# A tenth unit in the weight ring of a mixture-of-experts stage, and another home for an expert's finished rows

**Profile.** One profiled execution on the slowest core, in us unless ns is written; L12 is line 12 of the kernel. 1 busy time (PEld: TensorE's weight loads), 2 busy tenths in 40 slices (PEclk: granted clock), 3 DMA queues, 4 the chain that ended last, 5 costly groups with the idle time before them and its releaser, 6 DMA issues.

```text
span 1775.2 us, 21958 instructions
## 1 busy us (share of the span) xinstructions
PE 1589.4 (90%) x7916; PEld 996.6 (56%) x7917; DVE 676.9 (38%) x851; ACT 602.9 (34%) x860; POOL 178.4 (10%) x121
## 2 busy tenths in 40 slices
PE   4998999999997898987779999768999998899876
PEld 2754778887883584433336665224666543688322
DVE  0133456674104333010046564005665300788102
ACT  1103434443005421111145554114555311677111
POOL 0002029994002000000000000000000000000000
PEclk8988989999998598996789999878999999999875
DMA  9777077876546046999997667999676799999996
GB/s 349 264 242 262 1 248 251 280 248 191 207 150 237 24 168 219 372 371 375 369 370 261 230 226 253 375 371 329 234 255 204 257 371 372 348 370 341 356 373 229
DMA packets 350235, 486.04 MB, mean 274 GB/s; under 512 B 16614, under 2 KB 303928, under 8 KB 349881
## 3 DMA queue, kind: packets, MB, share of 16 engines
q1 hardware_dynamic: 330994, 436.14, 71.6%
q0 software_dynamic: 10368, 37.75, 6.0%
q10 hardware_dynamic: 8775, 10.77, 1.8%
HBM read 482.47 MB, written 5.27 MB: 275 GB/s over the span
## 4 chain that ended last, share of the span: by engine, by line
PE 63%; SPq 21%; DMA 4%; issue 4%; DVE 4%; ACT 3%; ACTq 1%; POOL 0%; DVEq 0%; PEldq 0%
SPq L554 14%; SPq L548 8%; PE ps L764 6%; PE ps L1145 5%; PE ps L755 5%; PE ps L1136 5%; PE ps L1137 4%; PE ps L1138 4%; PE ps L1187 3%; PE ps L1177 3%; PE ps L939 2%; PE ps L941 2%; PE ps L940 2%; PE ps L1179 2%; PE ps L1178 2%
## 5 line engine op out<-in xcount | busy, mean ns | idle before, releaser
L1145 PE MATMUL ps<-ring,ada_bg 128*32 128x512 f32 (+1 forms) x1120 | 201.9, 690 | 45.7 <-DMA ring<-in_moe_w_up 33.3
L1980 DVE TENSOR_TENSOR w_lo<-ring,w_hi 128x2048 fp32r<-128x2048 f32 x90 | 205.8, 2291 | 80.4 <-ACT w_hi L1533 80.4
L1995 DVE TENSOR_TENSOR ada_bg<-ps,g_silu 128x64 f32<-128x64 f32 (+1 forms) x98 | 23.9, 244 | 490.4 <-ACT g_silu L1550 490.4
L1533 ACT ACTIVATE w_hi<-ring 128x2048 fp32r<-128x2048 f32 x90 | 171.7, 1913 | 43.1 <-PE ps L1138 43.1
L1162 PEld LDWEIGHTS ps<-k_fold,ada_bg 128*128 128x128 f32 x784 | 110.7, 215 | 79.3 <-issue 59.7
L1541 ACT ACTIVATE ada_bg<-ps 128x512 f32<-128x512 f32 x98 | 57.8, 590 | 263.4 <-PE ps L1145 263.4
L1136 PE MATMUL ps<-w_hi,x_hi 128*128 128x512 f32 x336 | 136.9, 407 | 6.7 <-DVE w_lo L1980 6.7
L1137 PE MATMUL ps<-w_hi,x_lo 128*128 128x512 f32 x336 | 133.1, 396 | 0.0
L1138 PE MATMUL ps<-w_lo,x_hi 128*128 128x512 f32 x336 | 132.9, 396 | 0.0
L1187 PE MATMUL ps<-ring,ada_bg 128*32 128x512 f32 (+1 forms) x560 | 103.5, 692 | 30.8 <-DMA ring<-in_moe_w_down 27.0
L1145 PEld LDWEIGHTS ps<-ring,ada_bg 128*32 128x32 f32 (+1 forms) x1120 | 42.8, 125 | 149.1 <-issue 77.8
(11 more groups left out here) (326 smaller groups left out, 2530.4 us busy)
## 6 DMA issues: line engine op xcount, KB each, us to landing
ring<-in_moe_w_gate SPq DMA_DIRECT2D x160, 512.0 KB, 8.1
ring<-in_moe_w_up SPq DMA_DIRECT2D x160, 512.0 KB, 9.3
ring<-in_moe_w_down SPq DMA_DIRECT2D x160, 512.0 KB, 7.9
ada_w<-in_ada_w POOLq DMA_DIRECT2D x44, 512.0 KB, 4.2
ring_extra<-in_moe_w_down SPq DMA_DIRECT2D x32, 512.0 KB, 8.1
ring<-in_ada_w SPq DMA_DIRECT2D x24, 512.0 KB, 8.0
ring<-in_o_w_in SPq DMA_DIRECT2D x24, 512.0 KB, 4.5
ring_extra<-in_moe_w_gate SPq DMA_DIRECT2D x24, 512.0 KB, 7.3
```

The lines of the kernel that those rows point to most:

```text
L1145: last = mm(ps[row:row + w, c, :], x_raw[:, k, 0:w], m_slot(units[t])[:, q], start=(k < tiles), stop=(k >= KT - tiles))
L1533: do(w_hi[t][:], m_slot(i)[:], ACT.Copy).then_inc(m_w_hi, 1)
L1980: v.tensor_tensor(w_lo[t][:], m_slot(i)[:], w_hi[t][:].bitcast(F32), ALU.subtract).then_inc(m_w_lo, 1)
```

**Old kernel.**

| what | value |
|---|---|
| median of 3 runs | 1768.6 us (1761.91 to 1780.65) |
| the profiled execution | 1776.97 us, span 1775.2 us |
| TensorE matmul busy | 1589.4 us, 90% of the span |
| VectorE, ScalarE busy | 676.9 us, 602.9 us |
| DMA | 486.04 MB, mean 274 GB/s |
| expert weights into the buffers named ring | 160 transfers of 512 KB each of gate, up and down, median 8.1, 9.3 and 7.9 us from issue to landing |
| chain that ended last | PE 63%, SyncE's queue 21%, DMA 4% |

**Reference program.**

```python
D_MODEL, SEQ, N_EXPERTS, TOP_K, D_FF_EXPERT = 1024, 256, 8, 2, 3584

def swiglu(t, w_gate, w_up, w_down):
    return (jax.nn.silu(t @ w_gate) * (t @ w_up)) @ w_down

def moe(h, router_w, router_b, w_gate, w_up, w_down):
    b, s_len, d = h.shape
    t = h.reshape(-1, d)
    logits = jnp.dot(t, router_w, preferred_element_type=F32) + router_b.astype(F32)
    top_val, top_idx = lax.top_k(logits, TOP_K)
    top_w = jax.nn.softmax(top_val, axis=-1)
    gates = jnp.sum(jax.nn.one_hot(top_idx, N_EXPERTS, dtype=F32) * top_w[..., None], axis=1)
    out = jnp.zeros_like(t)
    for e in range(N_EXPERTS):
        out = out + gates[:, e:e + 1].astype(t.dtype) * swiglu(t, w_gate[e], w_up[e], w_down[e])
    return out.reshape(b, s_len, d)
```

**Modification.** The ring of the expert stage gets a tenth buffer, in the space of hT, and the table that gives units to the buffers beside the first seven is new. y_tok, which lay in hT's space, moves to that of x_lo. So VectorE waits for the previous expert's scatter before it writes x_lo of a full chunk, and SyncE waits for the router's matmuls, the last readers of hT, before it loads the tenth unit for the first time.

```diff
-MOE_SLOTS = 9
-SLOT_OF = {i: MOE_RING + j for j, uses in enumerate(((7, 17, 27, 36), (8, 19, 29))) for i in uses}
+MOE_SLOTS = 10
+SLOT_OF = {i: MOE_RING + j for j, uses in enumerate(((7, 15, 24, 32, 40), (8, 17, 25, 34, 41), (9, 19, 29, 38))) for i in uses}
 for _i in range(MOE_UNITS):
     SLOT_OF.setdefault(_i, (_i - sum(1 for _j in SLOT_OF if _j < _i and SLOT_OF[_j] >= MOE_RING)) % MOE_RING)
 SLOT_USERS = [[i for i in range(MOE_UNITS) if SLOT_OF[i] == slot] for slot in range(MOE_SLOTS)]
...
-    x_hi, x_lo = sb("x_hi", [P, KT, S], F32R, ff), sb("x_lo", [P, KT, S], F32R, ff)
+    x_hi = sb("x_hi", [P, KT, S], F32R, ff)
+    over = ExitStack()
+    y_tok = sb("y_tok", [P, 2, D], scope=over)
+    over.close()
+    x_lo = sb("x_lo", [P, KT, S], F32R, ff)
...
-    y_tok = hT_flat.rearrange("p (c d) -> p c d", c=2)
...
-    m_ring += [x_sb[:].rearrange("p c d -> p (c d)"), gate_post]
+    m_ring += [x_sb[:].rearrange("p c d -> p (c d)"), gate_post, hT_flat]
...
         sp.wait_ge(rows_in, 144)
         moe_load(0, 8)
+        sp.wait_ge(router_ps, 1)
+        moe_load(0, 9)
...
                 if kind == "full":
                     dve.wait_ge(m_x_hi[c], e + 1)
+                    dve.wait_ge(scat_ps, 2 * e + 2)
                     v.tensor_tensor(x_lo[:, :, c * P:(c + 1) * P], x_next[:, :, c * P:(c + 1) * P],
```

**Effect.** Change in run time: -0.52%.

| what | before | after |
|---|---|---|
| median | 1767.44 us (1758.82 to 1784.83, 15 runs) | 1762.31 us (1749.92 to 1770.31, 15 runs) |
| ratio | 1 | 0.9948, 95% interval 0.9923 to 0.9974 |
| the profiled execution | 1776.97 us, span 1775.2 us | 1764.44 us, span 1762.6 us |
| TensorE matmul busy | 1589.4 us | 1580.5 us |
| DMA | 486.04 MB, mean 274 GB/s | 486.04 MB, mean 276 GB/s |

By the ratio the change makes the kernel 0.52% faster, 9.2 us of 1767.44; the two medians differ by 5.1 us. The same program measured in a second series came to 0.9980 (0.9957 to 1.0003), 3.5 us by the ratio and not clear of nothing. Single runs of either program spread over 20 us and more, so the size of the gain is known only roughly from times. The traces say more. Of the 12.6 us between the two spans, 7.0 us had come about before the expert stage's first product (680.97 us before, 674.00 us after).

What follows compares the result with a forecast made beforehand. The prediction took TensorE to bound full-chunk experts and weight transfers the light ones. From 1768.6 us it took 11.3 us for four light stretches and added 0.5 us for the wait: 1757.8 us, forecast 1758, range 1749 to 1767.

Steps and rivals of the forecast that it cites:

- Two limits take turns, and only light stretches can gain: Expert stage: TensorE bounds full-chunk experts with no idle time to give back; weight transfers bound light ones at 368 to 374 GB/s.
- 2.83 us at each of four light stretches, 11.3 us: Ahead of the first expert and after the three full experts, the added unit's 1.05 MB spares 2.83 us each, 11.3 us.
- the sign of a full ring: After the single full expert, 309 GB/s was read as a light stretch beginning with a full ring, worth 2.83 us.
- the sixth expert's term: Light stretch after the second full-and-quad expert, 327 GB/s where it starts: one added unit was to spare 2.83 us.
- The order of the buffers: At an expert's end, the new slot order might let loads begin earlier, making the 0.6% gain up to twice as large.
- The new wait costs at most 0.5 us: Before the three full experts, x_lo waits for the scatter: moved by 0.3 us at one, at most 0.5 us for all.
- The single-unit term: At each light stretch beginning with a full ring: one more unit, 1.05 MB at 371 GB/s, spares 2.83 us.

**Why the prediction held in size, with two of its steps wrong.**

**Main cause.** The kernel became 0.52% faster (ratio 0.9948, 0.9923 to 0.9974; in a second series of the same program 0.9980, 0.9957 to 1.0003), because more of the next weights have landed or are under way when a light expert (one pair or quad chunk) begins, and light experts last about as long as their transfers. Each was measured from its begin to its 13th down product, the last but one of its 14, which starts when its weights land. The first, fourth and eighth expert together took 304.04 us before and 296.12 us after, 7.9 us less. With ten buffers and the new table, but the tenth unit held back at each expert change until it gave no head start, they took 301.09 us. So about 5.0 us come from the tenth unit's head start, and 2.9 us are left for the new assignment of units to buffers and the tenth buffer's use inside an expert. The whole kernel then took 0.9998 of before (0.9976 to 1.0021), for 0.9980 of the change in the same series; by times alone the two aren't apart.

**Two limits take turns, and only light stretches can gain: right.** Inside the fourth expert, a light one, the transfers run at 368 and 375 GB/s after and at 374 and 368 GB/s before. The long experts with a full chunk didn't get shorter: the third took 191.67 us before and 193.75 us after, the fifth 193.76 and 193.97 us, the seventh 137.42 and 137.46 us.

**"2.83 us at each of four light stretches, 11.3 us": this step failed.** The term was one unit's transfer time, and the stretches gave it very unequally. Held back and given free, the tenth unit is worth 1.4 to 1.7 us at the first expert (0.8 to 1.5 us by the second expert's 13th down product, where that stretch ends) and 3.2 to 3.3 us at the fourth. At the eighth it is worth at most 0.6 us (100.89 us held back, 100.97 and 100.26 us free). The prediction had taken 309 GB/s at the end of the full expert before it as the sign of a full ring. With the change the transfers there run at 372 GB/s in the last 16 us up to the scatter and at 368 GB/s in the 8 us behind it: the transfers are still catching up there, and an empty buffer is no head start. At the sixth expert the tenth unit is worth 1.8 us where a stall before it was short (105.73 us held back, 103.97 us with it held back at the first expert alone); but one profile of the change lost 3.0 us there against before and the other gained nothing.

**What undid the sixth expert's term: a stall before it.** It alone is a pair chunk behind a long full expert, and TensorE branches to code that it last ran some 600 us earlier. It then waits for nothing that the profile shows: 2.22 us before the change, 4.91 us after it, 2.32 us in the second profile of the same program, 7.05 us with nine buffers and the new lists. After the waits of 4.91 and 7.05 us the granted clock stood at 0.50, which is 1.2 GHz, where it had been 1.00, 2.4 GHz, and the first 16 products took 6.35 and 5.63 us for 3.65 us; after the wait of 2.32 us they took 5.35 us as well. With the buffers full and TensorE waiting, the transfers stand idle (4 GB/s in 4 us with the change), and the time isn't made good in a stretch that they bound. The prediction had no term for this. Since one program gave 11.93 and 9.35 us from scatter to first product, the length varies from run to run. Nothing shows that the change makes the long form more frequent: four profiles with ten buffers had 4.91, 2.32, 2.08 and 1.82 us, and four with nine or eight had 2.22, 2.23, 7.05 and 7.04 us.

**The order of the buffers: named only as an upside, and at most 2.9 us of the 7.9.** The prediction allowed up to twice the gain if the new order let loads begin earlier at the end of an expert. Nine buffers with the new lists gave 2.7 us over the three experts, ten with the tenth held back 2.9 us. They gave them at different places (0.8, 1.7 and 0.3 us; 0.7, 0.3 and 1.9 us), so how much is the lists' alone stays open. Nor do the transfers simply run earlier: before the seventh expert's end they ran at 352 and then 300 GB/s in two stretches of 16 us before the change, and at 258 and then 372 GB/s with it, about 0.35 MB less in all. A table can spoil as much: eight buffers with the old first list alone cost 1.97% (1.0197, 1.0148 to 1.0246), where one unit less was to cost 0.6%, because the next expert's first load waited for a late buffer and the transfers stood still.

**The new wait costs at most 0.5 us: right.** Before the seventh expert x_lo is written 3.74 us after the scatter's start instead of 3.39 us, and w_lo begins 5.12 us after it in both. With the rows moved and the ring as before, the kernel took 1.0011 of before (0.9975 to 1.0047) and the three light experts 303.96 us for 304.04 us.

**The sum.** Forecast 11.3 - 0.5 = 10.8 us, 1758 us; measured 1762.31 us by the median, 9.2 us less by the ratio of the first series and 3.5 us less by that of the second. From the stage's first product to its last scatter two profiles of the change took 1072.39 and 1068.46 us, for 1076.78 us before: 4.4 and 8.3 us. The single-unit term was too large at three of four places, and the 2.9 us left out of the sum made up for part of it. That is luck: the agreement is better than the reasoning was, and it rests on the first series.

**What to carry to other kernels.**

A deeper ring can pay once for each stretch that is bound by transfers and begins with a full ring; one unit, 2.8 us of transfer, gave between nothing and 3.3 us here. Look at the GB/s of the last microseconds before it and the first behind it, and count a stretch only if the transfers idle there. If the table changes too, they may not idle there any more: 300 GB/s became 372 here. With a fixed table of buffers and loads issued in order, the longest wait ahead of a load counts for all behind it, so check, where one round of units follows another, how late the buffers of the next round's first units come free. Where whole stage lengths differ by two or three microseconds, first take out TensorE's clock and stalls at branches, by measuring to an instruction that starts when its data land.

**What the runs showed of the hardware.**

Where TensorE turns to the pair chunk's code before the sixth expert, code that it last ran some 600 us earlier, it stood still for 1.82 to 7.05 us in eight profiles, and for 4.91 and 2.32 us in two of the same program. The instruction queue moves packets around that time. In the profile of nine buffers with the new lists, in the 3 us from 1400 to 1403 us, inside the wait of 7.05 us that the product at 1404.82 us ends:

```profile
q8 instruction: 2, 0.03, 7.3%
```

and before the change, in the 2 us from 1403 to 1405 us, just ahead of the wait of 2.22 us that the product at 1407.30 us ends:

```profile
q8 instruction: 1, 0.02, 3.0%
```

In both, the first product follows within 5 us. The Trainium skill, page "Runtime: NRT & Kernel Launch", section "Instruction fetch mechanics", says that a taken branch to a target outside the loaded pages forces a fetch by DMA before execution goes on, in blocks of 16 KiB. The traces fit this: two packets carry 0.03 MB and one carries 0.02 MB, and they come right ahead of the wait or inside it. That the fetch is what sets the length of the wait isn't shown, and whether packets come later when the weights' transfers fill the DMA engines was not tested.

The same tail of a light expert, from its 13th down product to its scatter, took 7.10 us before the change and 4.53 us with nine buffers and the new lists, with eight products in 1.94 or 1.06 us; in two profiles of the change the fourth expert's took 7.10 and 5.13 us. So it varies from execution to execution. The Trainium skill, page "TensorE: Matmul & The Clock Gate", Part 1, gives two levels of the clock, half and full, and calls the number of slow products variable from run to run; the rows here agree: the granted clock was 0.50 over the tail of 7.10 us before the change and 1.00 over the one of 4.53 us.
